# A two-layer DeltaNet and pooling decoder: early loads, a third dense PSUM bank, halved residual matmuls and a new order of turns

**Trace summary.** One profiled execution on the slowest core, in us unless ns is written; L12 is line 12 of the kernel. 1 busy time (PEld: TensorE's weight loads), 2 busy tenths in 40 slices (PEclk: granted clock), 3 DMA queues, 4 the chain that ended last, 5 costly groups with the idle time before them and its releaser, 6 DMA issues.

```text
span 2889.3 us, 53937 instructions; the slowest of 8 cores (2870.9 to 2889.3 us)
## 1 busy us (share of the span) xinstructions
PE 2328.3 (81%) x16890; PEld 1359.7 (47%) x16890; DVE 1614.7 (56%) x2654; ACT 1631.6 (56%) x2798; POOL 1196.2 (41%) x1530
## 2 busy tenths in 40 slices
PE   0677679978985899878966999779957995895997
PEld 0355468844543454534533555444524553443545
DVE  1567756365468647563477536564478533426534
ACT  0577676567476867574466665665568843312311
POOL 1355433353355436532346324543446443314312
PEclk9989777789997999989987999989978997896796
DMA  9677676455761587636542575656734666687696
GB/s 168 107 129 121 105 157 154 107 108 96 125 104 34 91 148 132 132 59 112 93 76 38 90 125 99 135 93 106 121 63 74 114 116 153 139 155 161 151 177 169
DMA packets 124641, 334.90 MB, mean 116 GB/s; under 512 B 14896, under 2 KB 16688, under 8 KB 124208
## 3 DMA queue, kind: packets, MB, share of 16 engines
q0 software_dynamic: 69840, 232.88, 49.7%
q1 hardware_dynamic: 54528, 98.59, 12.8%
HBM read 537.08 MB, written 28.62 MB: 196 GB/s over the span
## 4 chain that ended last, share of the span: by engine, by line
PE 56%; DVE 11%; ACT 10%; issue 9%; DMA 8%; POOL 4%; DVEq 0%; SPq 0%; ACTq 0%; POOLq 0%
PE ps L922 18%; PE ps L943 10%; PE ps L766 8%; POOL y L1747 3%; DMA XR<-x_p 3%; PE ps L1014 2%; DMA ws<-w_inp 2%; DVE big L1342 2%; PE ps L835 2%; PE ps L824 2%; PE ps L891 2%; DVE F L1348 2%; DVE H L1342 2%; DMA ws<-ada_wp 2%; PE ps L1041 2%
## 5 line engine op out<-in xcount | busy, mean ns | idle before, releaser
L922 PE MATMUL ps<-uf,ws 128*128 128x512 bf16 x2816 | 654.1, 384 | 30.6 <-ACT T L1239 11.4
L922 PEld LDWEIGHTS ps<-uf,ws 128*128 128x128 bf16 x2816 | 269.2, 99 | 342.4 <-issue 57.9
L766 PE MATMUL ps<-u,ws 128*128 128x512 bf16 x1536 | 393.4, 407 | 34.0 <-ACT F L1100 22.2
L1342 DVE TENSOR_TENSOR H<-H,ps 128x512 bf16<-128x512 bf16 x384 | 262.5, 684 | 248.4 <-PE ps L835 224.8
L1348 DVE SCALAR_TENSOR_TENSOR F<-F,convw 128x512 f32<-128x512 f32 x384 | 348.1, 906 | 32.6 <-DVE F L1348 0.5
L1169 ACT ACTIVATE H<-ps 128x512 bf16<-128x512 f32 x384 | 226.8, 591 | 165.3 <-PE ps L824 138.1
L943 PE MATMUL ps<-big,ws 128*128 128x512 bf16 x1408 | 312.2, 379 | 4.7 <-DVE big L1342 1.5
L1342 DVE TENSOR_TENSOR big<-T,ps 128x512 bf16<-128x512 f32 x176 | 120.6, 686 | 290.7 <-PE ps L922 258.5
L766 PEld LDWEIGHTS ps<-u,ws 128*128 128x128 bf16 x1536 | 151.9, 103 | 221.4 <-issue 89.6
L1239 ACT ACTIVATE T<-ps 128x512 f32<-128x512 f32 x176 | 105.0, 598 | 256.9 <-PE ps L922 256.3
L1747 POOL TENSOR_TENSOR Pt<-Pt,cst 128x512 f32<-128x512 f32 x128 | 170.0, 1328 | 176.4 <-DVE H L1342 114.6
(11 more groups left out here) (259 smaller groups left out, 4536.5 us busy)
## 6 DMA issues: line engine op xcount, KB each, us to landing
ws<-w_upp POOLq DMA_DIRECT2D x176, 512.0 KB, 7.1
ws<-w_inp POOLq DMA_DIRECT2D x96, 512.0 KB, 8.3
ws<-w_dnp POOLq DMA_DIRECT2D x128, 352.0 KB, 6.3
ws<-ada_wp POOLq DMA_DIRECT2D x48, 512.0 KB, 9.7
XR<-x_p SPq DMA_DIRECT2D x64, 256.0 KB, 5.8
Pt<-crow_d SPq DMA_DIRECT2D x64, 256.0 KB, 5.5
big<-S_in SPq DMA_DIRECT2D x64, 256.0 KB, 4.2
ws<-w_outp POOLq DMA_DIRECT2D x32, 512.0 KB, 7.2
```

What stands on the lines that cost most here:

```text
L766: ins = pe.matmul(pt, wt[:, k, hh_(step % 2)], u_t[:, k, :], start=(k == 0), stop=(k == KC - 1))
L922: ins = pe.matmul(pt, wt[:, k, hh_(0 if kind == "ug" else 1)], uf[:, k, :], start=(k == 0), stop=(k == KC - 1))
L1342: return v.tensor_tensor(out=out, in0=in0, in1=in1, op=op)
```

**Old kernel.**

| what | value |
|---|---|
| median of 3 runs (lowest to highest) | 2890.7 us (2889.52 to 2897.49) |
| profiled execution: time, span of the slowest core | 2890.79 us, 2889.3 us |
| spans of the 8 cores | 2870.9 to 2889.3 us |
| PE matmul busy | 2328.3 us, 81% |
| VectorE busy | 1614.7 us, 56% |
| ScalarE busy | 1631.6 us, 56% |
| GpSimd busy | 1196.2 us, 41% |
| DMA moved | 334.90 MB, mean 116 GB/s |

**Computes.**

```python
u = y * (1 + sc_m) + sh_m
if i % 2 == 0:   # layer 0: in-projection, conv, chunked gated delta rule, out-projection
    h, S, cv = gdn_mixer(u, gdn_S[j], gdn_conv[j], ...)
else:            # layer 1: causal means over 2, 4, 8, 16 tokens, one grouped matmul
    h, pb = pool_mixer(u, pool_buf[j], pos0, pool_w[j], pool_scale[j])
y = layer_norm(DN_ALPHA * y + ga_m * h, ln_g[i, 0], ln_b[i, 0])
u = y * (1 + sc_f) + sh_f
y = layer_norm(DN_ALPHA * y + ga_f * swiglu(u, ffn_w_up[i], ffn_w_down[i]), ln_g[i, 1], ln_b[i, 1])

# inside gated_delta_rule: C = 64, g is the cumulative log decay of a chunk
decay = jnp.exp(jnp.where(tri, g[..., :, None] - g[..., None, :], -jnp.inf))

def layer_norm(x, g, b):
    mu = jnp.mean(xf, -1, keepdims=True)
    var = jnp.mean(jnp.square(xf - mu), -1, keepdims=True)
    return (xf - mu) * lax.rsqrt(var + LN_EPS) * g + b
```

**Modification.**

- GpSimd's first weight loads no longer wait for VectorE's setup. The load of the pooling state and its sums come later, and two copies of old state rows to the outputs are issued late in the program.
- The first block's x is loaded directly into `y` (8 loads ahead of the sample x), and the modulation reads it there.
- Dense groups take turns in three PSUM banks (6, 7, 2). The sum of squares of a layer norm is one group of 8 matmuls (squares kept in `uf`) in that rotation, in place of single matmuls into bank 2; the sample state products go by pairs through the rotation and are copied out by ScalarE.
- The decay: VectorE subtracts the column term (64 more operations of 128x512), and ScalarE takes one Exp of 128x512 instead of four of 128x128 with a bias.
- Out-projection (16 matmuls) and down-projection (22) are each cut into two steps, `wa`/`wo` and `da`/`dn`, with one PSUM group.
- All five strings of turns are new (their text is left out here).

```diff
+NDB = 3
-    BANK_LQ = 2
+    DBANK = (6, 7, 2)
     def dbank(key):
-        return PS[6 + DIDX[key] % 2]
+        return PS[DBANK[DIDX[key] % NDB]]
         def dense_open(key):
             i = DIDX[key]
-            if i >= 2:
-                w.wait_ge(*dense_evac(DKEYS[i - 2]))
+            if i >= NDB:
+                w.wait_ge(*dense_evac(DKEYS[i - NDB]))
             return dbank(key)
...
-        def square_sum(L, dc):
...
-            w.wait_ge(*A_LSQ.at(L, dc))
-            pe.matmul(PS[BANK_LQ], one_bf[:], sq_tile(dc), start=(dc == 0), stop=(dc == KC - 1)).then_inc(P_LQ.s(L, dc))
+        def square_sum(L):
+            pt = dense_open(("lq", L))
+            for dc in range(KC):
+                w.wait_ge(*A_LSQ.at(L, dc))
+                ins = pe.matmul(pt, one_bf[:], uf[:, dc, :], start=(dc == 0), stop=(dc == KC - 1))
+            done(ins, ("lq", L))
...
-        def down(fi, dc):
-            pt = dense_open(("dn", fi, dc))
-            w.wait_ge(*V_HID.at(fi))
-            for half in range(2):
-                key = ("dn", fi, dc, half)
-                w.wait_ge(*wready(key))
-                for j in range(11):
-                    fc = 11 * half + j
-                    ins = pe.matmul(pt, wtile(key)[:, hh_(j)], big[:, fc, :], start=(fc == 0), stop=(fc == FC - 1))
-            done(ins, ("dn", fi, dc))
+        def down(fi, dc, half):
+            key = ("dn", fi, dc, half)
+            pt = dbank(("dn", fi, dc))
+            if half == 0:
+                dense_open(("dn", fi, dc))
+                w.wait_ge(*V_HID.at(fi))
+            w.wait_ge(*wready(key))
+            for j in range(11):
+                fc = 11 * half + j
+                ins = pe.matmul(pt, wtile(key)[:, hh_(j)], big[:, fc, :], start=(fc == 0), stop=(fc == FC - 1))
+            if half:
+                done(ins, ("dn", fi, dc))
...
-                w.wait_ge(*A_CUM.at(b, "c"))
-                w.wait_ge(*G_X2.at(u))
-                for hh in range(4):
-                    nc_ = dec[:, b % 2, 0, n * 16 + 4 * g + hh:n * 16 + 4 * g + hh + 1]
-                    ins = act.activation(out=Xt[:, hh_(hh)], in_=Xt[:, hh_(hh)], func=AF.Exp, bias=nc_)
-                ins.then_inc(A_DEC.s(u, "DT"))
+                w.wait_ge(*V_X.at(u))
+                act.activation(out=Xt, in_=Xt, func=AF.Exp).then_inc(A_DEC.s(u, "DT"))
...
+            if kind == "PY":
+                w.wait_ge(*A_CUM.at(b))
+                w.wait_ge(*G_X2.at(u))
+                tt(v4(Xt), v4(Xt), hcol(b % 2, 0, n, g), ALU.subtract).then_inc(V_X.s(u))
...
-        w.wait_ge(*V_SET.at(0, "Sb"))
-        w.wait_ge(*A_SET.at(0, "csil"))
+        begun = False
         for kind, *args in ORDER["POOL"]:
+            if kind != "ld" and not begun:
+                w.wait_ge(*V_SET.at(0, "Sb"))
+                w.wait_ge(*A_SET.at(0, "csil"))
+                begun = True
...
+        for k in range(KC):
+            sp.dma_start(out=y[:, k, :], in_=x_p[0][:, k * TB:(k + 1) * TB]).then_inc(d_y[k], 16)
         sp.dma_start(out=flat(ys[:]), in_=xs_p).then_inc(d_set["ys"], 16)
+        sp.dma_start(out=spool.rearrange("p a b c -> p (a b c)"), in_=spoolT).then_inc(d_set["spool"], 16)
...
             elif kind == "sm0":
-                w.wait_ge(*V_SET.at(0))
+                w.wait_ge(*V_PS.at(0))
                 sp.dma_start(out=sconv.rearrange("p a b c -> p (a b c)"), in_=sconvT).then_inc(d_sc, 16)
-                sp.dma_start(out=sconv_shift_o, in_=sconv_nat[:, 1:3, :]).then_inc(d_out, 16)
-                sp.dma_start(out=spool_shift_o, in_=spool_nat[:, 1:15, :]).then_inc(d_out, 16)
```

More of the change, by code:

```diff
@@ new lines @@
+        "mmmmmmmmYYbpppppppppppfpYYiYYmmippAYmmYpCKDEpFmmGpHYIJALCMDNEppFKpGYmHpIpJAYmLpCMiDNEYFmKGpmHmImJAmmLCiMDNEpFKpGYYHpImpJAmmmLCpDMENYFGKHpIpJ",
+        "ApYLCmMDEpFNpYGmHKpIYmJApLmCMmiNDEmmmFGKpHpIYJAppiCLDEMYFNmmmGKHmIpJApYmCLpDMENpFYpGKpHYmIJAppCLYDMEmFNmmSmGmHKImJASSSLCDEMFNGHKIiJASSmTLmMC",
+        "TDNiETFKTGTHbIppJApCLpDMENppFKGHTIfJATLCTMDNEpTFTGKpHTITJATCLTDMiENTFTpGpHTTIKTJATCLTiDTEpTFMGTHpINTTTJAKTCTTLTTDMENFXGK-HwI-JwAL-wCM-wDNEpp",
+        "FKpGp-wH-wI-wJAppCL-wDMiEqkFNGpHIpgJAuguguCgDgEuFuGiHKgupLpgMIuguNguJAgppCuguguDgEuFgGuHKguLguMgNuIgJAugCuDgEKuFguguGLhdHMhdppNhdIhdJAKhdppC",
@@ new lines @@
+        "hdDhEdpFpGLiHphdMIpNqkJApCDEFKGLHMIipNpoopKooJAooCLDMEppooFGqkHNpIJKALCMDNEpKFgGHuIgJAugCuDLgEppFMuGgHuINugpKJApigugugCuDLgEuMppFiGgupHpINgJ",
+        "AuCgDuEguFgGuHKgILuMJguNAgCuDgEuKguFgLGuHMgINuJAhdbppChdDpEpfKFhdLhdGMhHdIppJAihdppNChdDKiLEhdppFpkGMpHN5I555JAKqLCMDEFNGKH-wI-JAw-CwD-Ew55F",
+        "LGMHNI-Kwpp-w55pJp-wA-wVCLpkDpqEMiFNGHI4JKAgugu4gu4pp44gguu4gCLuDiEpp4FMg4GuH4IgJuNguAKgppCuD4LgEu44g4FuGgHu44gM4NugIKu4Jg4ugugAugC44DugE4uF",
+        "g4uGgHuRhdLRMIRNJhdppKhdARhdhdppRCRDhEdFRGhdppHLphdRMpkIiNpJApqKpLpCDEMFGViHoooINJAKLCMooo0D00E000FoNoG00pHVkIKpqpJpALCMDEFNGH4I44JgAgCuDguE",
@@ new lines @@
+        "KgFuLgMpGpHiIugJu44Ngu4AgppCu44gDiEu4Kg4uLppMg44uFgGuH4IpJpAgNuCgu4gDuE4uF4GgHuI4KJgLuM4AgbCNugDuE44gu4gppKFuGLgMH4uINRJAhdRChDKdEfppRhLFMdG",
+        "RhHNdRhIdppRihJAKdppCRhdDLiEppMpRFpGNhdKHVIkqJALCMDENFGK-HwI-JAw-CLwD-EMw-Fwpp-GNwppH-IwJA-wCpDqEkpKFGLHMINpipgJAguugCgDguEuFiuggGuHppKIuLgM",
+        "JAguNCugugppDgEuFuGgHuggugKuLIgJAMugCuNgDuEguFKgLugMuNuGhdHhdIppJhdAhdChdDpEpFKhLdGMhdppHphdIpiJkANqppCDEFioKGpoLMNHIoooJooAopKpLCpDMqEkNpFG",
+        "HKIJApLCgDMuEgNuFguGKgHpIpJAuLCgDMiEppuFNgGuHguIgJAugCiDuKgELpMpFuGgHNuIgpJpuAgCuDgEuFgGugHuIKgLJuMgNuAgugCuDgEKgLFuMGuHNhdIhdJAKhdChdDhEdLF",
@@ new lines @@
+        "IspYLCNDpsEAFOpGpsHKYpIYspLiCNADjEOFGKpHpIYpijCADLpENYFOGKHsIsspspYCLADNpEOFpsGKpYpHYsIsppCLDYNsEAFOGxxSSHSKISCiDLENAFOGxHKIjSSLiCNxDOTTxjAE",
+        "xFKxTTGxTHbIppCLDNpAEOFKsGpHspTsIpfsLCTTNDAEOTsFTpGKspHTIsTTiCLTDNAEjFTTOGppHTsTIKTiCLTTADjEpFNTGTTHpOTITTKTCTATLTTDNXEOFXGKHIwLwCANwDOEwppF",
+        "KGpspHwsIswipCwLpADwjEkNFnsGOsspHttttttttIpvvvsgvivgvvvgsCgDgEFGjHKgALppIgNgOggppCggDgEFgGHAKgLgNgOIggCDgEKAFggGLHNddppOssIddKiAdppCDdEssdpF",
+        "pGLjHspsNIdpOksnpiCDQQEQvFKvGLvHNAsjppOpoQQQoKIvQvvvQvoCLoDoNoEppFoGoAkHOnIKttttttttttvtLtCvNDtOEtttFKAvGgHpsvvvpsIvvgsigCDLAEgFpspGNgHsIOsg",
@@ new lines @@
+        "pKpjgsgsigCDLAEgNppFjGgpHpIxxgOCxDxgEgFxgGHKALIgNgOCgDgEKAgFgLGHNxgIxOxdbppCssDEpipfKAsFLsddGdNHIdppjssdpipOCDKsLEjAsppFpdGNkdpHOIKLCNDnEAFO",
+        "GvvKHvvvvvvIwwCADwEFLGNHOIwKwppswpspsiwVsCWpkDLwpAENnjFOGsttttttttttHtIttttt4svKvvvgivvvgA4gv4pp44sggs4gCLDjEpp4NFg4GH4IgOgKgpACpD4LgE44g4FG",
+        "gH44gN4OgKI4g4gggC4A4DgE4Fg4GgHLdNIOdppKssdiAddppCsDsEFdGdppHLspssNpdkIjOppKspnpiCQDQLENQQFGAQQVvvQWjHvIvvvvQOvKLCNooooDooEAFOGoopHVkIKWpnLC",
+        "NDttttttttttEttFtOGptHA4Ispstt4vvsg4vigCvDvvgvvEKAgLsgNFpGpHjIsgs44Og4igppCs44gDsj4Eg4KALppNg44FgGH4IpxxpgOxCgx4gDEx4F4GxgHI4KALxgN4xgbCODgE",
@@ new lines @@
+        "44g4gppKFsGLgNH4IAOsiCdDKEdfppLFNsdGsAOdHIdppjssKidppCsDLsjEpNppdFpGOAKHdVIWknLCNvDvvEOFvGvAHKvIwvvCLwDwAEwFNpwpGOspwspHIwiCwspDEkspnFKAGLHt",
+        "ttttttttNttttttOtIspjpggvvssivvgCvvgsDvvEgjFgGgHppKALIgNgOCggppDgEFGgHgggKAILgNCgODgEgFKALggNOGHdIdppdssiCdDdpEpFKALsdGsNppHdspsIsdpjkOsnppC",
+        "iDQvQvEQQvFvQjGQKQALpNQvvOvvHoIooooopKoLCpoDNpAEOkFpGnsHKttttttttttItvtvvvttttvvvLCpADNgEgOFgGsssHKgpIpiCLgDNsjEppAFsGgOHsIggsigCjKDAELgpNpF",
+        "GgHOIgppvgCDgEFgGgHIKgLNgOAggCDgEKgLFAGNHOIddAdCDdKELFNGddHIdOKLCNDdOEkFnKGHvIvvLvvNvOvvwwwwwww3wkntttttttttttttvttvtvvvvvvggggggggggggggggg",
@@ new lines @@
+        "uFuGHjuMIuuOJuABauuuDEuFGuHuuMuIOAJBuauDEuFuuGdHMdccccOdIdAJBadccccDdEdFccGcHcjcdMIccJnABttDatEOtFtGtcttHMIQQjQooOQQJQAQoBoooDQEaoFoMGHnIOtt",
+        "AtJtBttMDttOaEcFcGcHccuIcAJBucuDacEFMcuGcHcucIOuJAccccjuBuauDEMuFGjuHIJABuODaEuuFGuHIMJuuABOaDuEuFuGuHMIuABOaJdbccccdDEccFfccddGHMdIcJAcccjd",
+        "BcaOcdDcEcjdFGMH5I5OJAB55nDaMEttFttOGttHttwIAJBwawDE55FGMHwIOwcccw5c5Jc1ccABwcwWDacnEMFtcttttGtHtctcIO4jABuau4u4cc4c4cuu4JuDEjFM44GuH4IJuOBu",
+        "AauD4Eu444FuGHu44M4uOIu4J4uuABua4Du4E4uF4uGHuRdRMIRJOdccccdARBaddccRcRDcEdFRGdccHccccdRMcIcJAjOnBtt1DQttEaFQttttQGQWHZQMQQIQJjOABooooooD000a",
@@ new lines @@
+        "EM0F00ooG001OHcWInAJBttDttEtMtFtcGtaHcccI4cJ4AB4OcuDacuEFuMGccHcIcujJu44Ou4ABaccuc4c4DEuj44uM44uFGuH4IJABauOu4DuE4uF4GHuI4JMAu4BbuDOuE44u4cc",
+        "FuGccHM4auIRAJOBRdDdEfcRFccdGcRMaHdROIdccRccjAJBdccRccdDEjFRM1aGOdHWnIJABttMtDttEFOGatttHwIAJBwawDEwFMwccGcwccHcIcwJABwODacEnFcGttHtMttttItc",
+        "ccOccJAjuBucacDuEuFujGuHIuMABJuauOuDEuFuGHuuuIJBAuMauDOuEuFuMuuGOdHdIcJcccAdBaddDcEcFccdGMdccHccccdIcJAcjnBtOtDQttttEtFtQQaQjQQMQGoHQIoooJoo",
+        "AOooBacDMcEFnGOttHtItcAttttJBcacDcMEcuuFcOuGHIcAJBucDaMcEcjcuFcGcuHcOIuAJBuaDujEMFuGHuIOJuABuDEuFuGHuIJuMauAOBuuDEFauMGuHOdIdABJaddDEdFdMGHd",
@@ new lines @@
+        "CN9GpccppPwwNKACccpccpccG9ccPNKACpppppp9GPACNKK9GPACNG99Pw8zzAw8NCwKcczzwccGpcc8pzcclpzwlwPzccpcclll8zprrrrrrrrACccpNKcclPlll8lppppppGlACNKl",
+        "K8llPllllllGAllCN77P7G7A7787CNK77zzccccp787pz77zGP77z7ccccp88pz+8zccccppA8Cz8llNKccccrrPrQQrQrrrrGNKKACzzQQQGQQzPzzz8lzzlNlACrrrrrrGrrPNKppp",
```

(140 more changed lines are left out.)

130 lines of the change are left out of this document (45 added, 85 removed), and 9 rows, old and new, of the table LETTER.

**After the run.** New time over old: 0.9771, so faster.

The changed kernel took 2826.09 us (median of 4 runs, 2823.48 to 2831.81) against 2892.73 us (2889.52 to 2897.49) of the kernel before on the same chips: 0.9771 of before, 95% interval 0.975 to 0.9792, about 66 us less. In some executions of any of these kernels the cores of one die run several per cent longer at a lower granted clock, and every ratio here leaves those out. The profiled execution has a span of 2830.3 us on its slowest core, against 2889.3 us.

A forecast was written before the change was run, and what follows sets the result against it. The prediction took loads to bound the start and TensorE to be the nearest limit afterwards, with 561 us idle over dependent waits. It summed 18 + 8 + 20 = 46 us to 2846 us, 8 times in 10 between 2805 and 2885.

The forecast's parts named there:

- the start: Load-bound opening: loads issued at once take 12 us off the path, state copies and late x loads about 6; together 18 us.
- the third bank: Dense groups' waits on the bank's reader, about 11 us for the gate: a third bank takes most, 8 us in the sum.
- the new turns with the half steps: Gaps of the solve filled with dense work: a tenth to a fifth of TensorE's idle, about 40 us, 20 net.
- The decay: Delta rule's solve: one Exp instead of four shortens ScalarE, but the subtraction loads VectorE, the longer wait; gives little.
- the other side that it named: Solve and layer-norm chains behind dense steps, VectorE's extra 45 us on its path: about 2905 us; slower by over 0.3%, chance 0.07.
- Clock given back to a busier TensorE: Part of the turns' 40 us comes back because a busier TensorE is granted less clock; 20 us net left.

**Why the prediction was right, and which of its terms were mis-sized.**

The forecast was 2846 us, within 2805 to 2885 us; the time is 2826 us. The forecast's sum was 46 us, of 18 for the start, 8 for the third bank and 20 net for the new turns with the half steps. The measured gain is 66 us. The main cause is the third PSUM bank for dense groups: with the early loads alone the kernel took 0.9957 of the kernel before (0.9937 to 0.9977), and with the bank added, under the old turns, 0.9832 (0.9817 to 0.9847), 36 us less.

- The start, said to give 18 us on the path: right in size within the measurement. The first matmul on x moved from 85.40 to 67.46 us, and the start alone was worth 12 us (7 to 18). That it reaches the end was right too. The working was not: the 12 us of earlier loads didn't reach TensorE's first matmul, which came 5 us later (24.49 against 19.48 us), and the stretch ended earlier all the same.
- The third bank, 8 us: this is the term that was mis-sized, by more than four times. It was sized from one row, the up-projection's 10.9 us of waiting for ScalarE's reading. The same matmuls waited 10.4 us for a second reader, VectorE's product of gate and up, and 3.4 us for the sample tokens' product; their idle was 30.6 us in all. Adding the bank took that idle from 29.3 to 0.6 us, nearly all of it where feed-forward steps are interleaved with the delta rule. TensorE's busy time was shorter by 15 us as well, for which the prediction had no term.
- The new turns with the half steps, 20 us net: the size is close to what is left, the reason is not, so that it came near is luck. Its working is loose too: a tenth to a fifth of 561 us, less 18 us, is 38 to 94 us, of which 40 us is the bottom. With the residual projections whole again the changed kernel took 0.9767 (0.9727 to 0.9808), no different from 0.9771. With the decay back on ScalarE it took 0.9832 (0.9813 to 0.9851), the same as the old turns had reached with start and bank. So turns and halves gave nothing by themselves that the slowest core's time shows (averaged over the eight cores it is 5 us, 2824.1 against 2819.5 us on one chip).
- The decay, said to give little: under the old turns it costs 47 us (0.9994 of before), and under the new ones it gives 17 us (0.9771 against 0.9832). The prediction saw the conflict, less for ScalarE and more for VectorE with the longer wait, and the other side that it named, VectorE's extra steps on its path, is what the old turns show. What it missed is that the new turns would make the trade pay. The likely reason, from the rows and not from a run of its own, is that VectorE comes to the subtraction nearer to the time when GpSimd's product is there: its wait ahead of it is 28.5 us in the changed kernel and 52.8 us under the old turns.
- Clock given back to a busier TensorE, the reason for halving the turns' 40 us: it didn't happen in the whole change. The granted clock of the cores is 0.882 to 0.889 after, 0.877 to 0.890 before. The rows that it rested on don't show it either: the 0.65 after 2600 us stood where TensorE was busy 65.67 of 100 us, and from 400 to 600 us the clock was 0.74 at 195.82 us busy before and 0.71 at 186.00 us after.

The sum by the runs: start 12, bank 36, the turns, halves and grouped sums 0 (0.9832 in both, each with about 0.002 to either side), decay with the new turns 17: 65 of 66 us. The shares hold for this order of counting alone: with the decay on VectorE from the start, it is the new turns (with halves and grouped sums) that are worth 64 us (0.9994 to 0.9771). The last two terms can't be told apart further, as the decay is worth something only with turns that suit it. The new turns do need the bank's run-ahead: held to two groups at all but 15 places, the changed kernel took 1.0327 of before (1.0264 to 1.0391). What stays open is why TensorE's busy time fell by some 15 us with the bank, and where the decay's 17 us lie: with the decay back on ScalarE the solve's wait for ScalarE is 6 to 10 us longer, but that for VectorE 3 to 5 us shorter, and averaged over the eight cores the two kernels differ by 8 us only.

**What to carry to other kernels.**

Size a further PSUM bank by the idle time ahead of the dense groups with all readers of the group counted, not by the longest single wait, and take that as an upper bound of the idle time that it can end: the up-projection's 29.3 us went almost whole, of the in-projection's 34.6 us only 8.7 us did. Look for it where the readers have other work between two readings; where they had none, two banks left 0.4 us. An operation moved from one engine to another is worth what its place in the new engine's order makes it: the same subtraction was worth 17 us in one order and cost 47 us in another, and the idle time just before it was the longer in the second. An order of work made for three buffers isn't to be judged with two, nor the buffer by that order: give the buffer to the old order first.

**What the runs showed that was not expected.**

- Loads issued at 2.28 us instead of 14.29 us made TensorE's first matmul later, 24.49 us against 19.48 us. It waits for VectorE's setup, and the first small load of that setup lands for VectorE at 15.30 us, not 8.42 us. That this comes of sharing the DMA engines with the weights and with the block's x, which are both issued in that time, is likely and wasn't tested. The stretch as a whole still ended 17.9 us earlier.
- Under turns made for three banks, one group less of run-ahead isn't a matter of a few us: it cost about 160 us in 2826 us, and the granted clock of the two dies fell as well, from 0.886 and 0.885 to 0.875, although TensorE was idle for longer. The same was seen in the kernel with the decay under the old turns (0.875 to 0.879 by core in its profile). Idle time alone doesn't tell the clock: the kernel before was idle as long as that one (551 and 546 us, mean of six cores) and was granted 0.884, not 0.877. No run here isolates what set it.
